# One transformer-block kernel: sparse-attention heads by pair and branch, with fp32 scores in two row halves

**Profiler page.** The page is one execution under the profiler, slowest core; times in us unless marked ns, Lnnn a source line. Parts: engine busy times, 40 slices in busy tenths (PEclk is TensorE's granted clock), DMA queues, the critical chain, the costliest instruction groups (busy, mean ns, idle before and its releaser), DMA issues.

```text
span 2723.6 us, 31798 instructions
## 1 busy us (share of the span) xinstructions
PE 2647.1 (97%) x12944; PEld 2167.6 (80%) x12944; DVE 1435.9 (53%) x2140; ACT 1029.5 (38%) x1594; POOL 185.6 (7%) x167
## 2 busy tenths in 40 slices
PE   7999899999999989999999999989999999999998
PEld 5887788888777767888888888878887888888887
DVE  6688477774446664555434444244424545544432
ACT  3667332232346764323323223222224553322221
POOL 0000100000104442000010000000000000100000
PEclk8999999999999999999999999999999999999999
DMA  7433145555220001222332323222213222222331
GB/s 289 139 124 109 62 155 176 179 199 168 101 75 28 16 16 65 98 93 93 104 97 83 103 93 101 93 78 101 93 70 117 78 78 91 88 93 94 101 96 58
DMA packets 78754, 278.85 MB, mean 102 GB/s; under 512 B 8704, under 2 KB 11008, under 8 KB 78224
## 3 DMA queue, kind: packets, MB, share of 16 engines
q1 hardware_dynamic: 78608, 276.82, 29.6%
HBM read 274.69 MB, written 2.10 MB: 102 GB/s over the span
## 4 chain that ended last, share of the span: by engine, by line
PE 92%; DVE 4%; ACT 2%; issue 1%; DMA 1%; SPq 1%; DVEq 0%; ACTq 0%
PE bank L540 27%; PE bank L541 26%; PE bank L542 26%; PE bank L608 1%; PE bank L609 1%; PE bank L610 1%; PE bank L894 1%; PE bank L876 1%; PE bank L858 1%; DVE w_lo L1617 1%; PE bank L483 1%; PE bank L699 1%; DMA raw<-in_hg_v 1%; ACT w_hi L1076 1%; DVE h_lo_f L1709 1%
## 5 line engine op out<-in xcount | busy, mean ns | idle before, releaser
L540 PE MATMUL bank<-h_hi,w_hi 128*128 128x512 f32 (+1 forms) x2224 | 868.9, 391 | 13.7 <-DVE h_lo L1719 6.8
L542 PE MATMUL bank<-h_hi,w_lo 128*128 128x512 f32 (+1 forms) x2224 | 859.5, 386 | 0.0
L541 PE MATMUL bank<-h_lo,w_hi 128*128 128x512 f32 (+1 forms) x2224 | 859.5, 386 | 0.0
L1617 DVE TENSOR_TENSOR w_lo<-raw,w_hi 128x1024 fp32r<-128x1024 f32 (+2 forms) x430 | 522.2, 1228 | 464.5 <-ACT w_hi L1076 464.2
L1076 ACT ACTIVATE w_hi<-raw 128x1024 fp32r<-128x1024 f32 (+2 forms) x430 | 435.1, 1032 | 390.6 <-PE bank L542 334.1
L540 PEld LDWEIGHTS bank<-h_hi,w_hi 128*128 128x128 f32 x2224 | 419.6, 189 | 100.7 <-DVE h_lo L1719 9.6
L542 PEld LDWEIGHTS bank<-h_hi,w_lo 128*128 128x128 f32 x2224 | 419.7, 189 | 85.2
L541 PEld LDWEIGHTS bank<-h_lo,w_hi 128*128 128x128 f32 x2224 | 420.0, 189 | 82.8 <-issue 0.7
L540 PE MATMUL bank<-mid_hi,w_hi 128*128 128x512 f32 (+1 forms) x770 | 290.3, 377 | 0.0
L541 PE MATMUL bank<-mid_lo,w_hi 128*128 128x512 f32 (+1 forms) x770 | 289.4, 376 | 0.0
L542 PE MATMUL bank<-mid_hi,w_lo 128*128 128x512 f32 (+1 forms) x770 | 289.4, 376 | 0.0
(11 more groups left out here) (340 smaller groups left out, 2886.4 us busy)
## 6 DMA issues: line engine op xcount, KB each, us to landing
raw<-in_up SPq DMA_DIRECT2D x88, 512.0 KB, 3.4
raw<-in_bup SPq DMA_DIRECT2D x88, 512.0 KB, 3.2
raw<-in_ada SPq DMA_DIRECT2D x80, 512.0 KB, 4.2
raw<-in_down SPq DMA_DIRECT2D x32, 512.0 KB, 3.5
raw<-in_bdown SPq DMA_DIRECT2D x32, 512.0 KB, 3.5
raw<-in_b_conv SPq DMA_DIRECT2D x24, 512.0 KB, 3.2
staged<-in_ada SPq DMA_DIRECT2D x16, 512.0 KB, 13.7
raw<-in_down SPq DMA_DIRECT2D x16, 384.0 KB, 3.2
```

The source lines that it names most:

```text
L540: e.matmul(out[:, tokens], hi[:, ws], x_hi, start=first and i == 0, stop=False)
L541: e.matmul(out[:, tokens], hi[:, ws], x_lo, start=False, stop=False)
L542: m = e.matmul(out[:, tokens], lo[:, ws], x_hi, start=False, stop=last and i == nk - 1)
L1617: e.tensor_tensor(w_lo[q % SPLIT_SLOTS][:, 0:n], source[:, 0:n], hi.bitcast(F32), ALU.subtract).then_inc(weights_lo.up(q), 1)
```

**Timings so far.**

| what | value |
|---|---|
| time, median of three | 2727.3 us (2726.27 to 2728.23) |
| profiled execution: its own time | 2725.35 us |
| profiled execution: span | 2723.6 us |
| TensorE (PE) busy | 2647.1 us, 97% of the span |
| VectorE (DVE) busy | 1435.9 us, 53% |
| ScalarE (ACT) busy | 1029.5 us, 38% |
| GpSimd (POOL) busy | 185.6 us, 7% |
| chain that ended last: share of PE | 92% |
| mean granted TensorE clock | 0.989 |

**Reference program.**

```python
def hgrn2_mixer(h, w_in, w_out, g_norm, lb):            # first layer: 8 heads of 128
    q, f_pre, i_in, g = split(h @ w_in)
    ...                                                  # gated linear recurrence, in chunks
    o = rmsnorm(o, g_norm) * silu(g)
    return o @ w_out

def nsa_mixer(h, w_in, w_out, cmp_pe, cmp_w1, cmp_w2):   # second layer: 16 heads of 64, 4 key groups
    q, k_c, v_c, k_s, v_s, k_w, v_w, gate = split(h @ w_in)
    kc, vc = compress(k_c, ...), compress(v_c, ...)      # 31 compressed keys and values per group
    ...
    s_c = (q . kc) * scale - slope * dist_c;  p_c = softmax(masked s_c);  o_c = p_c . vc
    s_s = (q . k_sel) * scale - slope * dist; o_s = softmax(masked s_s) . v_sel   # branch 0
    s_w = (q . kw) * scale - slope * dist;    o_w = softmax(masked s_w) . vw      # branch 1
    o = gate0 * o_c + gate1 * o_s + gate2 * o_w
    return o @ w_out
```

**Patch.** The sparse layer now works by steps of a pair of heads and a branch (16 steps, as before). The two heads of a pair lie on partitions 0 to 63 and 64 to 127, for queries and for keys. Scores are plain fp32 matmuls with 64 rows of contraction, issued alternately for the two halves, each half into its own PSUM bank; the split and stacking of queries and keys goes away, and ScalarE copies both once. The compressed part is done for a pair at once. The query product is made in two halves of 256 tokens, and the last two key tiles are made inside the first two steps. In the recurrence, the small score squares are issued by size instead of by chunk, the last head's operations stand in other places among the parts of the output product, and ScalarE loads a function table earlier.

```diff
-                for c in range(4):
-                    for i, half in reversed(list(enumerate(HG_SQUARES))):
+
+                for i, half in reversed(list(enumerate(HG_SQUARES))):
+                    for c in range(4):
...
             qs = take(*(("hg_out", (n,)) for n in range(4)))
-            outs = [open_bank(G, "hg_out", n) for n in range(3)]
+            outs = []
 
             def out_part(n, k0, nk):
+                if k0 == 0:
+                    outs.append(open_bank(G, "hg_out", n))
                 last = k0 + nk == KT
                 multiply([outs[n]], [qs[n]], FULL, rows(on_hi, on_lo), lambda k: hg_vec("split", k), k0, nk, k0 == 0, last,
                          [("hg_out", n) if last else ("part", qs[n], k0)], w0=k0)
 
+            hg_scores(7)
             out_part(0, 0, 6)
             fold()
             mod_ring[0] = S
             hg_mean_of_squares(6)
-            hg_scores(7)
+            hg_states(7)
             out_part(1, 0, 6)
-            hg_states(7)
+            hg_output(7)
             out_part(2, 0, 6)
-            hg_output(7)
-            outs.append(open_bank(G, "hg_out", 3))
-            out_part(3, 0, 6)
             hg_mean_of_squares(7)
-            for n in range(4):
+            out_part(3, 0, 5)
+            for n in range(3):
                 out_part(n, 6, 1)
-            for n in range(4):
+            for n in range(3):
                 out_part(n, 7, 1)
...
+            out_part(3, 5, 3)
...
-            for i in (6, 5, 7):
-                products(2, [("nsa_kv", i)])
...
+            G3, S4 = Ring(range(3)), Ring(range(3, 7))
...
+            def query_half(pair, half):
+                if half == 0:
                     q_unit[0], = take(("nsa_q", (pair,)))
...
+                out = open_bank(G3, "nsa_q", pair, half)
+                multiply([out], [q_unit[0]], HALVES[half], rows(h_hi, h_lo), h_made(2, 1), 0, KT, True, True, [("nsa_q", pair, half)])
...
+            def scores(t, group):
+                pair, br = t // 2, t % 2
+                outs = [open_bank(S4, "s", t, half, group) for half in range(2)]
+                at_ = [slice(64 * half, 64 * half + 64) for half in range(2)]
...
+                for i in SCORE_TILES[group]:
+                    wd = (i + 1) * P
+                    for half in range(2):
+                        last[half] = e.matmul(outs[half][:, SCORE_AT[i]:SCORE_AT[i] + wd], q[at_[half], i * P:(i + 1) * P],
+                                              nsa_k[pair // 4][at_[half], br, 0:wd], start=True, stop=True)
+                if group == 1 and br == 0:
+                    w.wait_ge(*nsa_act("kc"))
+                    for i in range(4):
+                        for half in range(2):
+                            a = 2 * P + NC2 * i
+                            last[half] = e.matmul(outs[half][:, a:a + NCMP], q[at_[half], i * P:(i + 1) * P],
+                                                  kc[at_[half], pair // 4, :], start=True, stop=True)
+                for half in range(2):
+                    last[half].then_inc(filled.up("s", t, half, group), 1)
...
-                    to = out[:, NC2 * i:NC2 * (i + 1)]
-                    lhs = nsa_q[n % 3][:, i * P:(i + 1) * P]
-                    e.matmul(to, lhs, kc_hi[:, g, :], start=True, stop=False)
-                    m = e.matmul(to, lhs, kc_lo[:, g, :], start=False, stop=True)
-                m.then_inc(filled.up("cs", n), 1)
-
-            def branch_scores(n, br, i):
-                pair, par, _ = NSA_STEPS[n]
-                keys, wd = k2[pair // 4], (i + 1) * P
-                out = open_bank(S, "s", n, br, i)
-                lhs = nsa_q[n % 3][:, i * P:(i + 1) * P]
-                w.wait_ge(*nsa_vec("q", n))
-                w.wait_ge(*nsa_vec("keys", 4 + 2 * br + pair // 4))
-                e.matmul(out[:, 0:wd], lhs, keys[:, par, br, 0, 0:wd], start=True, stop=False)
-                e.matmul(out[:, 0:wd], lhs, keys[:, par, br, 1, 0:wd], start=False, stop=True).then_inc(filled.up("s", n, br, i), 1)
-
...
-                    at_ = slice(64 * half, 64 * half + NCMP)
-                    m = e.matmul(psum[7][64 * half:64 * half + 64, :], vc[at_, NSA_STEPS[2 * k + half][2] // 4, :], pc_t[at_, :],
+                    at_ = slice(NC2 * half, NC2 * half + NCMP)
+                    m = e.matmul(psum[7][64 * half:64 * half + 64, :], vc[at_, NSA_STEPS[2 * pair + half][2] // 4, :], pc_t[at_, :],
...
-            query_part(0, 0, KT)
-            for n in range(16):
-                late = n - 1
-                for i in range(3):
-                    branch_scores(n, 0, i)
-                if n < 14:
-                    query_part(n // 2 + 1, 4 * (n % 2), 4)
-                branch_scores(n, 0, 3)
-                compressed_scores(n)
-                if late >= 0:
-                    compressed_transposes(late)
-                    branch_transposes(late, 0)
-                for i in range(2):
-                    branch_scores(n, 1, i)
-
-                if n >= 2 and n % 2 == 0:
-                    pair_values(n // 2 - 1, 0)
-                    compressed_values(n // 2 - 1)
-                elif n >= 2:
-                    pair_values(n // 2 - 1, 1)
-                branch_scores(n, 1, 2)
-                if late >= 0:
-                    branch_transposes(late, 1)
-                branch_scores(n, 1, 3)
+                m.then_inc(filled.up("cv", pair), 1)
+
+            for half in range(2):
+                query_half(0, half)
+            for t in range(16):
+                pair, br = t // 2, t % 2
+                scores(t, 0)
+                scores(t, 1)
+                if t < 2:
+                    later_keys(5 + 2 * t)
+                else:
+                    values(t - 2)
+                    if br == 0:
+                        compressed_values(pair - 1)
+                scores(t, 2)
+                if pair < 7:
+                    query_half(pair + 1, br)
+                if br == 1:
+                    compressed_transposes(pair)
+                if t >= 1:
+                    transposes(t - 1, 0)
+                    transposes(t - 1, 1)
...
+            values(14)
+            compressed_values(7)
             no_part(0, 0, 7)
-            compressed_transposes(15)
-            branch_transposes(15, 0)
+            transposes(15, 0)
             no_part(1, 0, 7)
-            pair_values(7, 0)
-            compressed_values(7)
-            branch_transposes(15, 1)
+            transposes(15, 1)
             no_part(2, 0, 4)
-            pair_values(7, 1)
+            values(15)
             no_part(2, 4, 3)
...
+                if h == 8:
+                    load_log_exp()
...
-            load_log_exp()
...
-            def stack_keys(tile):
-                keys, br = k2[tile % 2], (tile - 4) // 2
+            def keys_copy(tile):
                 w.wait_ge(*filled("nsa_kv", tile))
-                for par in range(2):
-                    src = bank("nsa_kv", tile)[64 * par:64 * par + 64, :]
-                    for half in range(2):
-                        e.activation(keys[64 * half:64 * half + 64, par, br, 0, :], src, ACT.Copy).then_inc(nsa_act.up("keys", tile, par), 1)
-
-            for i in (0, 1, 2, 3, 4, 6, 5, 7):
+                e.activation(nsa_k[tile % 2][:, (tile - 4) // 2, :], bank("nsa_kv", tile), ACT.Copy).then_inc(nsa_act.up("keys", tile), 1)
+                emptied["nsa_kv", tile] = nsa_act("keys", tile)
...
-            def queries(pair):
...
+            def query_copy(pair, half):
+                w.wait_ge(*filled("nsa_q", pair, half))
...
+                tokens = HALVES[half]
+                e.activation(nsa_q[pair % 2][:, tokens], bank("nsa_q", pair, half)[:, tokens], ACT.Copy).then_inc(nsa_act.up("q", pair, half), 1)
+                emptied["nsa_q", pair, half] = nsa_act("q", pair, half)
...
-                    e.activation(nsa_q[n % 3][0:64, :], bank("nsa_q", pair)[64 * half:64 * half + 64, :], ACT.Copy).then_inc(nsa_act.up("q", n), 1)
```

More of the change, by code:

```diff
@@ L369, in build @@
         pe_bias = at("nsa_pe_bias", shared + 26 * KB, [P, 1])
-        nsa_q = [nsa_take(f"q{i}", [P, T], F32R) for i in range(3)]
-        bias_h = ada_acc
+        nsa_q = [nsa_take(f"q{i}", [P, T]) for i in range(2)]
+        bias_h = ada_acc + [nsa_take(f"bias{i}", [P, T]) for i in range(2)]
         dist = nsa_take("dist", [P, T])
@@ L375, in build, with probs_of, probs_t_of, blocks_of @@
         dist_c = cols[:, 0:4 * NCMP].rearrange("p (a n) -> p a n", n=NCMP)
-        pc = [nsa_take(f"pc{i}", [P, 4, NCMP]) for i in range(2)]
+        pc = [nsa_take(f"pc{i}", [P, 4, 2, NC2]) for i in range(2)]
         gate = nsa_take("gate", [P, 4, 48])
         valid0 = nsa_take("valid0", [P, 1])
-        kc_hi = nsa_take("kc_hi", [P, 4, NC2], F32R)
-        kc_lo = nsa_take("kc_lo", [P, 4, NC2], F32R)
+        kc = nsa_take("kc", [P, 2, NCMP])
         vc = nsa_take("vc", [P, 4, HD])
[L383 to L394, removed]
```

(236 more changed lines are left out.)

201 lines of the change are left out of this document (50 added, 151 removed).

**After the run.** Run time went down by 0.51%.

The changed kernel takes 2713.62 us (median; 2713.13 to 2715.09) against 2727.3 us before: a ratio of 0.9949, with a 95% interval of 0.9937 to 0.9961. That is 13.7 us less, faster as forecast, but well under half of the 33 us that were forecast. The profiled execution has a span of 2713.4 us and took 2715.09 us itself, while the one of before took 2725.35, so the two traces differ by 3.4 us less than the medians do.

A forecast was written before the change was run, and what follows sets the result against it. TensorE was taken to set the sparse stage's pace; about 25 us from eight pairs, 4 from keys and key tiles and 4 from the recurrence's end made about 33 us, giving 2694 us, range 2674 to 2718 (faster 0.86).

The forecast's parts named there:

- Scores in row halves: Sparse-stage scores: if the row halves share time, 2.3 us per step, 4.6 per pair instead of 6.4, a gain of 1.8.
- its greatest risk: Sparse scores: row halves run one after the other, 8.6 us per pair, time about 2736 us; slower given 0.08.
- TensorE's work per pair: Sparse stage: TensorE, busy 24.23 of 25.53 us, sets the pace; with part of the waits gone, a pair takes about 22.3.
- The three parts that were to shrink: Sparse stage, per pair: scores gain 1.8 us, compressed scores 0.7, four compressed transposes 0.4.
- The waits: Sparse stage: part of about 1.3 us of waits per pair goes, because a query needs one copy instead of a split.
- The edges of the sparse stage: Sparse stage's edges: keys need no stacking and the last key tiles fill the first steps, about 4 us.
- The recurrence: Recurrence's end: TensorE idle 7.1 of 58 us; the new order and earlier table load give back about 4.
- The term that carried the forecast: Sparse stage: 3.2 us less per pair, times eight, about 25 us, plus about 4 us from keys and key tiles.
- the small term: Recurrence's end: about 4 us of TensorE's idle time given back by the new order and earlier table load.

**Why the forecast had the side right and the amount and the place wrong.**

**The main cause.** The time fell by 13.7 us because of the recurrence of the first layer, and the rebuilt sparse stage, which was to bring 29 us, brought nothing. With the recurrence's part alone the kernel took 2712.58 us, 14.8 us less than the 2727.38 of the kernel before beside it; with the sparse part alone it took 2729.52 us, no gain (ratio 1.0008, interval 0.9998 to 1.0017).

**Scores in row halves: mechanism right, size off.** The forecast said that two fp32 matmuls on different row halves share the time, so that a step's scores cost 2.3 us. They cost 2.56 us, where one after the other they would take an estimated 4.3. What the forecast named as its greatest risk, halves that run in turn, did not come. The Trainium skill, in "TensorEngine Tiling (Array Packing)", Key Properties, says that tiles of the array work independently; the trace agrees, with 2.56 us for two halves that cost 2.15 us each at the measured rate of fp32 columns.

**TensorE's work per pair: the step that failed by most.** A steady pair, which took 25.53 us, was to take 22.3 and took 25.10. Of the 2.8 us missed, 2.0 are TensorE's work and 0.8 its waits. The forecast took 2.9 us off a pair's 24.2 us of TensorE work by adding up the parts that shrink, and left the others at their old cost. Measured from start to start, per pair:

| part | before, us | after, us | change |
|---|---|---|---|
| scores (before: the rest of the pair's busy time) | 6.6 | 5.1 | -1.5 |
| compressed scores | 1.6 | 0.8 | -0.8 |
| compressed transposes | 0.9 | 0.4 | -0.4 |
| forty transposes of probabilities | 4.0 | 5.2 | +1.2 |
| query product | 5.5 | 6.0 | +0.5 |
| values, compressed values | 5.6 | 5.6 | 0 |

The three parts that were to shrink gave 2.7 of the 2.9 us. Two parts that the forecast left as they were took 1.7 back, some 14 us in eight pairs. The transposes now come twenty in a row, and share three PSUM banks with the query product and the compressed transposes: ten cost 1.29 us on average instead of 1.01, and the second ten wait for ScalarE to empty the banks of the first. That reason is read from the order of the two traces and from short waits for the copies; it was not tried by itself. The query product in halves of 256 columns needs twice as many matmuls, at 0.12 us each where 512 columns took 0.23. Busy time per pair fell from 24.23 to 23.29 us, by 0.9 instead of 2.9.

**The waits: the step that failed next.** The forecast had a pair's 1.3 us of waits shrink to about 1.0, because a query needs one copy instead of a split. They grew to 1.8 us. In the new order the query's copy stands on ScalarE behind the exponentials of the last score tile, those stand behind its maxima, and the maxima stood on VectorE behind the low part of an older pair's output, which itself waited 1.30 us for ScalarE. The copy is what empties the bank for the transposes, so TensorE stood 1.75 us in the second step of a steady pair. With that one low part moved behind the maxima, the wait fell to 0.26 us, the pair to 23.63 us, and the kernel to 2700.26 us, 13.4 us less. That is as much as the whole change had brought, from the place of one VectorE instruction per pair. It is more than this step of the forecast had missed, for two reasons: 0.35 us of waits are left in a pair where the forecast left 1.0, and TensorE's granted clock stays at 1.00 in two places where it had fallen, to 0.94 in one pair and 0.90 in the last stretch (in the traces 10.3 us are waits and 5.9 are clock). A copy that is shorter is no gain if it has moved behind other work in its engine's queue.

**The edges of the sparse stage.** The forecast put 4 us on dropping the stacking of keys and on key tiles that fill the first steps. By the traces, the stretch from the compressed keys' product to the end of the last values fell from 254.6 to 252.5 us. Seven steady pairs at 0.43 us each account for 3.0 of it, and one of them gave 1.6 back, at 26.73 us with a granted clock of 0.94; under 1 us is left for the edges. (The stretch ahead of it, from the layer's norm on, took 59.9 us in this trace and 58.4 before; it took 59.9 with the recurrence's part alone too, so the sparse change is not what made it longer.) Up to the first steady pair, TensorE's waits did not shrink: before they were 5.9 us, most of it for VectorE's maxima to free a score bank and 1.4 for a query's split, and after they are 6.8 us, for the copies of keys and queries.

**The recurrence: right direction, far too small.** The forecast put 4 us on the waits at the recurrence's end, and nothing on the order of the squares. The order of the squares alone gave 6.1 us (2721.27 us with nothing else changed): the same 56 instructions take 1.23 instead of 1.94 us, in eight heads, where TensorE is the limit. Before, the squares went through sizes 64, 32 and 16 in each of four chunks, twelve stretches of one size; now there are three. 0.71 us for nine changes of size less is 0.08 us each on average. The Trainium skill, "TensorEngine Tiling (Array Packing)", Key Properties, says that a change of tiling mode drains TensorE; the gain agrees in direction, but no run here separates the drain from other costs of the change. The end of the recurrence gave 8.7 us by difference, more than the 7.1 us that TensorE stood idle there. Of that 7.1, 4.3 were a wait for a bank among three opened at once and 2.8 the last head's chain, with one table load of 1.28 us on it; after, 2.0 us of other waits are left. So 5.1 us of the 8.7 are idle time that went. The clock is a second part that the forecast left out: behind the waits of 4.3 and 2.8 us before, and of 2.0 us after, TensorE ran at mean granted clocks of 0.53, 0.50 and 0.58 for 3 to 4 us each time. By these means the lower clock cost an estimated 3.3 us before and 1.7 after. The other 2 us were not settled; the executions of either kernel scatter over 3.5 to 4.5 us. Nor was it tried which of the three edits there (the banks, the places of the last head's operations, the table load) gave how much.

**Why the sum still fell on the right side.** By luck. The term that carried the forecast, 29 of its 33 us, gave nothing, and the small term, 4 us for the recurrence, gave 14.8. Two errors partly cancelled: the sparse stage was over-estimated by about 29 us, the recurrence under-estimated by about 11.

**What to carry to other kernels.**

When a stage is reordered, cost every part of the engine that sets the pace again, the unchanged ones too: here transposes issued twenty in a row through three banks took 2.58 us instead of 2.02, and a query product in halves 6.0 instead of 5.5. Then follow each copy that frees a bank through the queue of its engine, and the queue of the engine ahead of it, because a shorter copy placed behind a late instruction makes a longer wait. And small edits of a long change (a loop order, a bank opened later, a table load moved) deserve a line each in the forecast, times the number of heads.

**What the runs showed of the hardware.**

The recurrence's small matmuls on parts of the array were quicker with equal sizes next to each other: 56 instructions took 1.23 us in three stretches of one size and 1.94 us in twelve. Two streams of fp32 matmuls with 64 rows each, in different row halves and with outputs in different banks, ran 1.7 times as fast as one after the other would (4.30 us estimated by the columns, 2.56 us measured). And a wait of TensorE can cost more than its length: at the end of the sparse stage, 255 instructions were busy 44.62 us at a mean granted clock of 0.90 behind a wait of 3.8 us, and 40.31 us at 1.00 behind one of 2.3 us. It does not always: of five steady pairs of the changed kernel with the same wait of 1.75 us, four kept a clock of 1.00 and one fell to 0.94, which cost 1.6 us.
